# A diffusion backbone's mixture of experts: who copies the indices, how weights are cut into packets, and who places the function tables

### What is the reference?

```python
def hier_moe(h, w_group, b_group, w_router, b_router, w_gate, w_up, w_down):
    g_logits = h @ w_group + b_group                 # 4 groups, the best one is taken
    grp = jnp.argmax(g_logits, axis=-1)
    e_in = (h @ w_router + b_router).reshape(n_tok, 4, 8)[jnp.arange(n_tok), grp]
    top_v, top_i = lax.top_k(e_in, 2)                # the best 2 of the group's 8 experts
    gates = p_grp * jax.nn.softmax(top_v, axis=-1)
    ...
    def expert_block(args):
        xblk, e = args                               # w_gate, w_up 1024x512, w_down 512x1024
        return (jax.nn.silu(xblk @ w_gate[e]) * (xblk @ w_up[e])) @ w_down[e]
    ...                                              # rows times gate, added up by token
```

### Which lines change?

It has three parts.

1. VectorE, after its copy of a block's output, copies that block's scatter index and the gather index of block b + 3, drains, and only then reports. GpSimd's loop holds waits and the two indirect DMAs alone, the scatter now ahead of the gather.
2. An expert's weights are read with each partition taking 8 (gate, up) or 4 (down) neighbouring rows, one run of 16 KB, where it took two runs of 8 KB. So that features still match, the half rows hold fours of features in turn (features 8p to 8p + 3 in one, 8p + 4 to 8p + 7 in the other), and the gate and up matmuls read 256 of their 512 columns as pairs with gaps of two.
3. ScalarE's tables are loaded by hand where a stage begins. One table serves Exp, Ln and Square.

```diff
--- before.py
+++ after.py
...
                     last = pe.transpose(ps[g % 4][:, P * i:P * i + P], src(g, i), ident)
                 last.then_inc(sig("turned"), 1)
-        def scalar_turn(act, book, dst, g0=0, alone=False):
+        def scalar_turn_halved(act, book, g0):
+            b = book.base("turned", 8 - g0) - g0
+            book.base("turned_out", 4 - g0 // 2)
+            for g in range(g0, 8):
+                act.wait_ge(sig("turned"), b + g + 1)
+                dst = rowsY[:, g // 2, :].rearrange("p (x f c) -> p f x c", x=2, c=4)[:, 64 * (g % 2):64 * (g % 2) + 64, :, :]
+                act.activation(dst, ps[g % 4][:, :].rearrange("p (f x c) -> p f x c", x=2, c=4), ACT.Copy)\
+                   .then_inc(sig("odd_turned_out" if g % 2 else "even_turned_out"), 1)
+        def scalar_turn(act, book, dst, g0=0):
             b, h = book.base("turned", 8 - g0) - g0, book.base("turned_out", 4 - g0 // 2) - g0 // 2
-            for g in range(g0, 8, 1 if alone else 2):
+            for g in range(g0, 8, 2):
                 act.wait_ge(sig("turned"), b + g + 1)
                 act.activation(dst(g), ps[g % 4][:, :].rearrange("p (i t) -> p i t", i=4), ACT.Copy)\
                    .then_inc(sig("odd_turned_out" if g % 2 else "even_turned_out"), 1)
...
+        EXP, SILU, SIGMOID, SIN = "natural_log_exp_and_others", "silu_and_others", "sigmoid_and_others", "trig_and_small"
+        functions_loaded = [None]
+        def functions(act, name):
+            if functions_loaded[0] != name:
+                act.preload_act_table_set(name)
+                functions_loaded[0] = name
         def scalar_rms(act, book, L, which, t0=0, before=None):
+            functions(act, EXP)
             b = book.base("square", KT)
             for k in range(KT):
                 if which == 1:
...
             dve.drain()
         def scalar_gate_columns(act, L):
+            functions(act, EXP)
             act.wait_ge(sig("gate_columns"), L + 1)
             act.activation(floorT[:, :, :], ps[6][:, 0:32].rearrange("p (j r) -> p j r", j=4), ACT.Exp)
         def scalar_gates(act, L):
+            functions(act, EXP)
             act.wait_ge(sig("gate_size"), L + 1)
             act.activation(gt[TMP2], gt[TMP], ACT.Exp, scale=-1.0)
             act.drain()
...
         def scalar_filters(act, L, book):
             for i in range(2):
+                functions(act, SIN)
                 act.wait_ge(sig("filter_angle"), 2 * L + i + 1)
                 act.activation(HA(i), HA(i), ACT.Sin).then_inc(sig("filter_sine"), 1)
                 yield
+            functions(act, EXP)
             for n in range(2):
                 act.wait_ge(sig("filter_windowed"), 2 * L + n + 1)
                 if n == 1:
...
             return sig(f"{name}_layer{L}")
         def rows_of_expert(ap):
-            return ap.rearrange("o (q p c) n -> p (o q) (c n)", q=2, p=P)
-
-        def halves(ap):
-            return ap.rearrange("p (q m) -> p q m", q=2)
+            return ap.rearrange("o (p c) n -> p (o c n)", p=P)
+        def hidden_half(w, k, q):
+            return w[:, 512 * k:512 * k + 512].rearrange("p (m x c) -> p m x c", x=2, c=2)[:, :, q, :]
         def sync_experts_ahead(sp, L):
             if L == 0:
...
                 for j, name in enumerate(names):
                     if x == 1:
                         sp.wait_ge(lk(f"{name}_loaded", L), 16)
-                    sp.dma_start(halves(third(x, j)), rows_of_expert(a["moe_" + name][L][x:x + 1, :, :]))\
+                    sp.dma_start(third(x, j), rows_of_expert(a["moe_" + name][L][x:x + 1, :, :]))\
                       .then_inc(lk(f"{name}_loaded", L), 16)
         def sync_moe(sp, L):
...
                         sp.wait_ge(lk("down", L), first + 1)
                     sp.sem_inc(sig("sync_steps"), 1)
                     src = a["moe_" + name][L][bass.ds(e, 1), :, :]
-                    sp.dma_start(halves(third_at(buf, j)), rows_of_expert(src)).then_inc(lk(f"{name}_loaded", L), 16)
+                    sp.dma_start(third_at(buf, j), rows_of_expert(src)).then_inc(lk(f"{name}_loaded", L), 16)
         def tensor_moe(pe, L):
             n = pairs(pe, L)
...
                             x = xe(h)[:, P * (k % 4) + BLK * (k // 4):P * (k % 4) + BLK * (k // 4) + BLK]
                             for q in range(2):
                                 last = pe.matmul(ps[2 + j][BLK * q:BLK * q + BLK, 0:256], x,
-                                                 third(h, j)[:, 512 * k + 256 * q:512 * k + 256 * q + 256],
+                                                 hidden_half(third(h, j), k, q),
                                                  start=(k == 0), stop=(k == KT - 1))
                         last.then_inc(lk("gate_up", L), 1)
                     pe.wait_ge(lk("hidden", L), b + 1)
...
                     dve.tensor_tensor(act_t, act_t, ps[3][:, 0:256], ALU.mult).then_inc(lk("hidden", L), 1)
                     dve.wait_ge(lk("down", L), b + 3)
                     dve.wait_ge(lk(f"output_{h}_written", L), 16 * i + 16)
-                    dve.tensor_copy(yb(h), ps[5 + h][:, :]).then_inc(lk("output_copied", L), 1)
+                    dve.tensor_copy(yb(h), ps[5 + h][:, :])
+                    dve.tensor_copy(si[:, h:h + 1], sidx[:, bass.ds(b, 1)])
+                    dve.tensor_copy(gi[:, h:h + 1], gidx[:, bass.ds(b + 3, 1)])
+                    dve.drain().then_inc(lk("output_copied", L), 1)
         def pool_moe(pool, L):
             pool.wait_ge(sig("rows_in_dram"), 16 * (L + 1))
...
             with pool.Fori(0, n) as i:
                 for h in range(2):
                     b = 2 * i + h
-                    pool.wait_ge(lk("rows_turned", L), b + 2)
-                    pool.sem_inc(sig("pool_steps"), 1)
-                    pool.tensor_copy(gi[:, h:h + 1], gidx[:, bass.ds(b + 3, 1)])
-                    pool.drain()
-                    gather(gi[:, h:h + 1], 1 - h)
                     pool.wait_ge(lk("output_copied", L), b + 3)
                     pool.sem_inc(sig("pool_steps"), 1)
-                    pool.tensor_copy(si[:, h:h + 1], sidx[:, bass.ds(b, 1)])
-                    pool.drain()
                     pool.indirect_dma_start(out=yrows[L],
                                             out_offset=bass.IndirectOffsetOnAxis(ap=si[:, h:h + 1], axis=0),
                                             in_=yb(h), in_offset=None, bounds_check=last_output, oob_is_err=False)\
                         .then_inc(lk(f"output_{h}_written", L), 16)
+                    pool.wait_ge(lk("rows_turned", L), b + 2)
+                    pool.sem_inc(sig("pool_steps"), 1)
+                    gather(gi[:, h:h + 1], 1 - h)
             for h in range(2):
                 pool.wait_ge(lk(f"output_{h}_written", L), 16 * n + 16)
             pool.sem_inc(sig("pool_steps"), 1)
...
             for L in range(DEPTH):
                 t0 = lo(L)
                 scalar_rms(act, book, L, 0, 0, first_modulation if L == 0 else None)
-                scalar_project(act, L, "ml", chain(idle(8), scalar_gates(act, L)))
+                scalar_project(act, L, "ml", chain(idle(10), scalar_gates(act, L)))
                 scalar_gate_columns(act, L)
                 meet(act, me, book)
                 scalar_mlstm(act, L, book)
                 meet(act, me, book)
+                functions(act, SIN)
                 scalar_project(act, L, "hy", chain(idle(2), scalar_filters(act, L, book)))
                 meet(act, me, book)
                 scalar_hyena(act, L, book)
...
                 scalar_merge(act, L, book)
                 meet(act, me, book)
                 scalar_rms(act, book, L, 1, t0)
-                scalar_turn(act, book, rows_dst(rowsY), 2 * (t0 // P), alone=True)
+                scalar_turn_halved(act, book, 2 * (t0 // P))
                 act.drain()
                 z = t0 // P
                 act.dma_start(hrows[L].rearrange("(t p h) n -> p t (h n)", p=P, h=2), rowsY[:, z:, :])\
```

More of the change, by code:

```diff
@@ L575, in scalar_project @@
             between = iter(between)
+            if phase == "ml":
+                functions(act, SILU)
             conv = [t for t in tiles if t["L"] == L and t["phase"] == phase and t["kind"] == "conv"]
@@ L589, in scalar_project @@
                 q = t["q"]
+                if t["kind"] == "sigmoid":
+                    functions(act, SIGMOID)
                 act.wait_ge(sig("projected"), q + 1)
```

### What does the profiler show before the change?

How to read it: one execution, slowest core, us unless ns; L and a number is a source line. 1 busy time by engine, 2 the same in 40 slices (tenths; PEclk the granted TensorE clock), 3 DMA queues, 4 the chain that set the end, 5 groups by cost and what they waited for, 6 DMA issues and landing times. The chain is left out here.

```text
span 2943.6 us, 33357 instructions
## 1 busy us (share of the span) xinstructions
PE 2546.3 (87%) x12301; PEld 1503.2 (51%) x12302; DVE 656.6 (22%) x1566; ACT 591.7 (20%) x1232; POOL 219.9 (7%) x363
## 2 busy tenths in 40 slices
PE   7988989899999996977898959888999997877775
PEld 3554455554444444544544536646668884444443
DVE  1333251551010013000000033433341112000002
ACT  3232200552000002111111122320351011111111
POOL 5000000000000000111121200000000001111111
PEclk9988999999999997999999979899999997999997
DMA  7201102113555432999989532211213466999991
GB/s 255 72 29 50 43 1 71 22 37 125 197 193 193 171 143 118 397 419 420 403 344 391 215 113 75 64 49 38 58 44 115 150 246 254 419 418 414 411 398 49
DMA packets 186392, 561.04 MB, mean 191 GB/s; under 512 B 24058, under 2 KB 129080, under 8 KB 133824
## 3 DMA queue, kind: packets, MB, share of 16 engines
q1 hardware_dynamic: 170816, 536.04, 47.6%
q0 software_dynamic: 14656, 20.68, 2.1%
q10 hardware_dynamic: 832, 3.15, 0.3%
HBM read 562.40 MB, written 22.02 MB: 199 GB/s over the span
## 5 line engine op out<-in xcount | busy, mean ns | idle before, releaser
L1869 PE MATMUL banks<-arena,Y 128*64 128x256 f32 x4352 | 498.7, 385 | 103.0 <-DMA arena<-in_moe_w_gate_dram 55.4
L1869 PEld LDWEIGHTS banks<-arena,Y 128*64 128x64 f32 x4352 | 326.7, 139 | 297.6 <-issue 106.9
L564 PE MATMUL banks<-hT,arena 128*128 128x512 f32 (+1 forms) x1216 | 448.4, 525 | 26.1 <-ACTq L358 12.9
L564 PEld LDWEIGHTS banks<-hT,arena 128*128 128x128 f32 x1216 | 233.9, 194 | 226.9 <-issue 202.1
L1459 PE MATMUL banks<-hT,arena 128*128 128x512 f32 (+1 forms) x1024 | 337.0, 487 | 0.4 <-ACTq L358 0.4
L1459 PEld LDWEIGHTS banks<-hT,arena 128*128 128x128 f32 x1024 | 193.2, 190 | 140.9 <-issue 127.7
L1884 PE MATMUL banks<-arena,scr 128*64 128x512 f32 x1088 | 256.0, 613 | 6.1 <-ACT scr L1903 5.8
L1459 PE MATMUL banks<-Y,arena 128*128 128x512 f32 (+1 forms) x512 | 170.3, 486 | 0.0
L1884 PEld LDWEIGHTS banks<-arena,scr 128*64 128x64 f32 x1088 | 79.3, 140 | 135.7 <-issue 118.6
L1914 DVE TENSOR_TENSOR scr<-scr,banks 128x256 f32<-128x256 f32 x68 | 28.6, 421 | 530.8 <-PE banks L1869 530.8
L1459 PEld LDWEIGHTS banks<-Y,arena 128*128 128x128 f32 x512 | 97.3, 190 | 67.8 <-issue 61.2
(11 more groups left out here) (350 smaller groups left out, 2418.3 us busy)
## 6 DMA issues: line engine op xcount, KB each, us to landing
arena<-in_moe_w_gate_dram SPq DMA_DIRECT2D x59, 2048.0 KB, 15.1
arena<-in_moe_w_up_dram SPq DMA_DIRECT2D x59, 2048.0 KB, 15.2
arena<-in_moe_w_down_dram SPq DMA_DIRECT2D x59, 2048.0 KB, 15.1
arena<-in_w_in_dram SPq DMA_DIRECT2D x76, 1024.0 KB, 5.2
arena<-in_w_ada_dram SPq DMA_DIRECT2D x48, 1024.0 KB, 6.3
arena<-in_w_branch_dram SPq DMA_DIRECT2D x32, 512.0 KB, 3.4
arena<-in_w_out_dram SPq DMA_DIRECT2D x8, 1024.0 KB, 4.9
arena<-moe_outputs POOLq DMA_DIRECT2D x6, 1024.0 KB, 7.1
```

The costliest lines, as they stand in the source:

```text
L564: last = pe.matmul(bank[:, t["t0"]:], w, hT[:, k, t["t0"]:], start=(k == 0), stop=(k == KT - 1))
L1869: last = pe.matmul(ps[2 + j][BLK * q:BLK * q + BLK, 0:256], x, third(h, j)[:, 512 * k + 256 * q:512 * k + 256 * q + 256], start=(k == 0), ...
```

### How fast was the old version?

| | |
|---|---|
| time, median of 3 executions | 2950.95 us (2950.67 to 2951.85) |
| the profiled execution's own time | 2945.44 us |
| its span | 2943.6 us |
| TensorE matmuls busy | 2546.3 us (87%) |
| ScalarE busy | 591.7 us (20%) |
| VectorE busy | 656.6 us (22%) |
| GpSimd busy | 219.9 us (7%) |
| DMA traffic | 561.04 MB, mean 191 GB/s |
| gate and up matmuls (L1869), 4352 | 498.7 us busy |
| down matmuls (L1884), 1088 | 256.0 us busy |
| weight transfers of 2048 KB, 3 x 59 | 15.1 us each from issue to landing |

### What was predicted before the run?

DMA was taken to bound some 600 us of the expert loops, TensorE their rest, projections and matmuls the remainder. Packets 9 + GpSimd 8 + tables 20 - small costs 2 = 35 us; forecast 2914 us, range 2888 to 2936.

### Did it help?

New time over old: 0.9867, so faster.

The kernel after the change took 2911.41 us (median of 4, 2908.67 to 2912.65) against 2950.81 us before (2947.21 to 2951.85): ratio 0.9867, 95% interval 0.985 to 0.9884. The profiled execution took 2912.2 us, its span is 2910.4 us.

The account below looks back on a forecast made before the run.

Parts of the forecast that it names:

- Tables, forecast 20 us: Function table loads in norms, at the filters' Exp and Ln, and mLSTM and gate loads: 20 us saved in all.
- both loads in each of the five norms: Each norm loads a table for Ln and one for Exp mid-chain while every engine waits; removing them saves 12.8 us.
- GpSimd, forecast 8 us: Expert loops: TensorE waited 12.5 us for gathered rows; issuing without a drain should return most, about 8 us.
- almost nobody on the path waits for GpSimd: Expert loops: GpSimd's copies and drains fill its turn, yet TensorE waited only 12.5 us for gathered rows.
- Packets, forecast 9 us: DMA-bound stretches of the expert loops, some 600 us: 16 KB packets save at most 13 us, taken as 9.
- The time per packet: Weight DMA: 13 ns per packet plus 38 ns per KB, so 16 KB packets should be about 2% faster.
- a sign that the forecast named: Expert loops: TensorE's 55.4 us wait for gate weights can shrink by as much as the larger packets save, 9 us.
- The 2 us: Cost of the strided row store and the small copies on VectorE, put at under 2 us.
- the strongest way to slower: Gate and up matmuls: gapped pair reads stretch 499 us by a fifth, kernel about 2990 us; slower given 0.08.
- The clock: Whole kernel: some of the 35 us gain may be lost to a lower granted clock; no size given.

### Why was the prediction right?

The time was forecast at 2914 us within 2888 to 2936 us; it came out at 2911.41 us. (Its terms add up to 35 us, which makes 2916 us, and not 2914.) The terms held less well than their sum.

**The measured cause.** Put in one after the other, the function tables took 19.8 us off (2943.96 to 2924.18 us), VectorE's index copies with GpSimd's loop freed of drains 11.8 us more (to 2912.41 us), both on one chip. Packets of 16 KB for gate and up weights alone, without pairwise reads, took off another 9.0 us (to 2903.36 us). The change itself has 16 KB for all three matrices and pairwise reads. Compared with the kernel without these two it is 1.0 us shorter by the medians, some 5 us by the ratios (0.9867 and 0.9885), which the intervals do not separate, and 5.7 us shorter in the two expert loops of the traces. So most of the 39 us is tables and index path, and what packets and pairwise reads net together is small.

**Tables, forecast 20 us: right in size, wrong in its items.** Outside the expert loops the trace before has 949.3 us, and the six traces with tables placed by hand have 928.2 to 936.6 us, 13 to 21 us less. The forecast counted both loads in each of the five norms as gained, 12.8 us, which is 2.6 us a norm. At the start of layer 1 the norm's chain on ScalarE took 13.3 us before and 13.6 us after, because the load by hand stands at the head of the stage, where every engine waits for it. The norm ahead of layer 1's experts, whose table was already loaded, gained 1.8 us. How the rest divides was not measured. The 34 loads in the expert loops were free: with the tables alone the loops took 539.6 and 453.9 us, against 539.4 and 454.9 us before.

**GpSimd, forecast 8 us: right in direction, measured 12 us.** The forecast said that almost nobody on the path waits for GpSimd, as TensorE waited only 12.5 us for rows. With VectorE copying the indices and GpSimd's loop free of drains, the wait for these rows was gone, and all of the gain in the loops came in layer 0's, 539.6 to 525.2 us. What the forecast failed to see is how near the limit that engine stood. Its turn was gather, drain, scatter, drain: 14.8 us a block, of which about 12 us were two drains, against 15.0 us for an expert's weights. Each drain lasted until the indirect DMA before it had landed, whose time to landing was 2.1 to 7.8 us: in all 110 places of the trace where one follows the other directly, the drain was 0.38 to 0.50 us shorter than that time.

**Packets, forecast 9 us as a term of its own: the step that failed.** The time per packet was read well: the rate rose from 419 to 425 GB/s, 1.4% where about 2% was estimated from the 1 KB and 8 KB rates. But this gain reaches the kernel's time only with the drains gone. With 16 KB packets and GpSimd's old loop the kernel took 2989.16 us, 65 us more than with 8 KB and the same loop: the indirect transfers landed in 8.0 and 7.8 us instead of 6.6, GpSimd's turn grew to 17.8 us, and TensorE waited 124.0 us for rows. Two drains put back into the finished kernel, with no copy beside them, cost even more (3008.37 us). The terms are not additive, and the sum came out because the change has both parts at once. By luck a sign that the forecast named came true as well: TensorE's wait for gate weights was to shrink by the 9 us, and went from 55.4 to 45.6 us, but it was 45.9 us already with packets of 8 KB, once VectorE copied the indices.

**Small costs.** The 2 us were meant for the strided row store and VectorE's copies. Neither was measured by itself; the activation that writes a tile's rows took 0.60 us before and after, and the copies are inside the 12 us gained above. The reading of weights as pairs of floats with gaps had no term in the sum, and stood there only as the strongest way to slower. It raised a gate or up matmul from 379 to 388 ns, a block's 64 of them, which overlap, from 7.08 to 7.42 us, and the busy time of the group from 498.7 to 517.5 us. With neighbouring columns read again, and 16 KB packets kept for gate and up, it was 379 ns and 495.0 us. Part of this is hidden in waits: without the pairs, and with the down matrix in packets of 8 KB, TensorE waited 40.8 us for up weights and 18.9 us for ScalarE's hidden tile, with them 33.5 and 11.4 us. Layer 0's loop was 4.0 us shorter without the pairs, in one trace each. The Trainium skill, "SBUF — State Buffer", section "Door 1: The DMA port swizzle (why `[64,N]` ≈ `[32,N]`)", says that two accesses to a 16-byte line are enough for full bandwidth. Pairs of floats with gaps of two make just that, and a block's matmuls still took 4.8% longer here; the measurement decides. The forecast had feared 20% on the group of matmuls; it grew by 3.8%.

**The clock.** The mean granted clock, as a share of the full 2.4 GHz, was 0.954 in the trace before and 0.956 in the one after, so between the two it neither gave nor took. With 16 KB packets and the drains it was 0.93. Between 1270 and 1320 us the kernel with these packets and the old loop showed 0.89, the one with two drains put back 0.93, and all kernels without that pair 1.00. How much of the slowdown is due to the clock was not measured.

### What carries over to other kernels?

Take the turn of every engine in a loop, drains and all, and set it beside the pace of what bounds the loop: an engine at 14.8 us beside a bound of 15.0 us hides nearly everything in the waits' list and yet decides what the next change is worth. A GpSimd drain behind an indirect DMA lasted here until that DMA had landed, so copy its indices on another engine, and do that before anything that makes small transfers land later, such as larger packets beside them. A function table placed by hand should stand in a wait of its engine, not behind a meeting of all engines: of two norms, the one with the load at the head of its stage gained nothing, the one whose table was already there 1.8 us.

### What did the runs show of the hardware that was not expected?

- A GpSimd drain lasts as long as the indirect DMA issued before it is under way: about 6.1 us where that landed in 6.6 us, 1.7 us where it landed in 2.1 us, and 0.85 us when the last one had landed.
- Beside larger packets on one queue, small transfers on another land later: with the drains, gather and scatter landed in 8.0 and 7.8 us beside 16 KB packets and in 6.6 us each beside 8 KB; without the drains, gathers landed in 9.7 us instead of 7.3.
- Moving operands read as pairs of floats with gaps of two take 388 instead of 379 ns per 256 columns, and 7.42 instead of 7.08 us for 64 matmuls in a row.
- Between 1270 and 1320 us TensorE was busy 38.3 of 50 us at a granted clock of 0.89 in the kernel with 16 KB packets and the old loop, where it waited three times for rows, up to 4.1 us, and 37.6 of 50 us at 1.00 in the kernel before, where it waited seven times for weights, up to 1.7 us.
